# Weight slots halved in size and doubled in number, and the first loads asked for together, in an eight-core decoder trunk

## The chip, the cores and the metric

The kernel runs on all 8 cores of one Trainium2 chip. Each core works on its own piece of the sequence and never talks to another core. The metric is the device time of the slowest core in microseconds (us), one launch. A change of under 1% can hardly be told from none.

## The reference

Four layers over x of shape (2, 8192, 1024). Each layer is a token mixer (kind `i % 3`) and a gated convolution FFN, both between RMS norms that are shifted, scaled and gated by vectors computed from c:

```
mod = silu(c) @ mod_w[i] + mod_b[i]          # 6 vectors of 1024: shift, scale, gate, twice
h = rmsnorm(x, g) * (1 + sc_m) + sh_m
kind 0: u = h@w1+b1; u = a*sigmoid(gate); causal depthwise conv, 31 taps; LayerNorm; silu; @w2+b2
kind 1: causal means over windows 2/4/8/16 minus h; four 256x256 products
kind 2: B, C, v = split(h @ w_in); (B * conv3(C * v)) @ w_out
x = x + gt_m * rmsnorm(y, g')
h = rmsnorm(x, g) * (1 + sc_f) + sh_f
u = causal conv3(h @ w_up) + b;  y = (silu(gt) * v) @ w_down      # 1024 -> 2*2816 -> 1024
x = x + gt_f * rmsnorm(y, g')
```

## The kernel before, in words

A core owns 2048 positions plus 86 of history. They stay in SBUF (`xres`, channels on partitions, 8 pieces of 128 channels) through all eight stages: `STAGE = "AFBFCFAF"` (A convolution module, B pooling, C short convolution, F FFN). Each stage runs over three sub-batches `b` of about 711 positions. Everything else of changing size lives in the `arena`, 72 units that a planner hands out.

The order of all work is worked out once on the host. `make_plan` walks the big matrix products of TensorE in program order (`pw1`, `conv`, `pw2`, `up`, `dn`, `cin`, `co`) and puts background steps between them as a budget allows (`CREDIT`, `MODS_PER`, `DEBT`, `CAP`): sums of squares (`sum`), normalisation (`pre` on VectorE, `prh` on ScalarE writes the bf16 tile `h`), gate and residual (`post`), and the modulation vectors (`mld` loads 512 KB of `modw` into the arena on SyncE's queue, `mod` multiplies and adds it up on VectorE, L1415). The result is one list, `STEPS`; every engine goes through it in order and does its own part, so an engine that waits holds up all that stands behind it in the list. The planner also decides which arena place a tile gets and so which event it must wait for.

**Weights.** They lie in DRAM as f32 and are cast to bf16 on the way by DMAs that GpSimd issues (L1019). They go round a ring of `WRING = 4` slots of 2048 columns (512 KB). One load feeds one `up` or `pw1` step, half a `dn` or `cin` step, or two `pw2` or `co` steps. GpSimd issues use k when it comes to the step of use k-3 (`WDEPTH`), and only when the step that used the slot last has ended. A `dn` step is 44 matmuls (L1119, `wslot<-wdn`, two parts of 11 weight blocks) and frees both its slots at its end. A `cin` step is 48 matmuls (L1214, `wslot<-cwin`), waits for both its loads before the first matmul, and frees both at its end. An `up` step is 32 matmuls (L1105). GpSimd also multiplies the two halves of the FFN's gate (`upv`, L1029), which `dn` reads.

**The start.** SyncE asks for c, the first sub-batch of x (`ldx 0`, L950), small tables, and 16 modulation vectors (`MRING = 8` buffers). `pre 0` is the first normalised piece (L1490); each piece then has its two vectors multiplied (L1415), its scale formed (L1424, L1427), and is written by ScalarE (L1277). `pw1` (L1131) starts when all eight pieces are there and the last is masked (L1499). The second sub-batch of x (`ldx 1`) and the table `awt` are asked for after the sixteenth vector. ScalarE squares it (L1236), TensorE sums the squares (L1092). Each `pw1` result goes to DRAM (`glud<-arena`, L976) and comes back shifted (`arena<-glud`, L992) for the depthwise convolution (L1149).

**Sums.** For stages in `RUN = (1,)` the squares of y are summed piece by piece between the `dn` steps (`ysm`, L1080); elsewhere 16 matmuls (L1092) do it in one go. The pooling stage's small products are `grp` (L1197), fed by VectorE (L1623, L1632).

## Time and profile before

| | |
|---|---|
| median of 3 runs (lowest to highest) | 3259.78 us (3242.26 to 3265.42) |
| profiled execution, its own time | 3246.57 us |
| its span on the slowest core (core 6) | 3245.0 us |
| spans of the eight cores | 3208.8 to 3245.0 us |
| TensorE busy / VectorE busy / ScalarE busy / GpSimd busy | 2829.1 / 2121.8 / 1633.1 / 858.4 us |
| mean granted TensorE clock, core 6 | 0.942 |

The profiled execution lies 13.2 us under the median. Around the span there are 1.6 us. TensorE is idle for 3245.0 - 2829.1 = 415.9 us. Issuing a DMA isn't counted as busy time.

### The profile page before, as it was taken

What the parts mean: (1) busy time and instruction counts of PE and PEld (TensorE: products, weight loads), DVE (VectorE), ACT (ScalarE), POOL (GpSimd) and SP (SyncE); (2) the same over time, 40 slices, a digit from 0 to 9 for tenths busy, and PEclk for the clock granted to TensorE, in tenths of its full rate; (3) what the DMA queues carried; (4) which work ended last, traced back from release to release, by engine and by line L of the source; (5) the groups of instructions that cost most, each with busy time, mean ns of one, the idle gap of its engine ahead of it and who ended that gap; (6) DMA issues with size and microseconds to landing.
All of it is one profiled execution on the core that took longest, in us unless ns stands there. A gap on an engine that the chain in (4) does not pass through costs nothing.

```text
span 3245.0 us, 55890 instructions; the slowest of 8 cores (3208.8 to 3245.0 us)
## 1 busy us (share of the span) xinstructions
PE 2829.1 (87%) x20556; PEld 1788.6 (55%) x20556; DVE 2121.8 (65%) x2600; ACT 1633.1 (50%) x2093; POOL 858.4 (26%) x935
## 2 busy tenths in 40 slices
PE   2678599998697896999989999899998888999997
PEld 1345366655364563665555555566665555766664
DVE  3457767585786767848557677584846465748492
ACT  2435555555555555555434465454544465655452
POOL 0022223241140331414211124142421232324141
PEclk7789799999798897999999999999999998999998
DMA  8888766867366563767677775777778774666775
GB/s 212 205 201 192 178 130 103 179 122 136 60 111 129 92 106 77 117 118 137 121 157 160 157 146 105 169 129 157 128 131 159 154 141 82 110 104 106 138 136 103
DMA packets 159820, 438.01 MB, mean 135 GB/s; under 512 B 17728, under 2 KB 48448, under 8 KB 159552
## 3 DMA queue, kind: packets, MB, share of 16 engines
q0 software_dynamic: 90000, 271.10, 51.3%
q1 hardware_dynamic: 69552, 163.34, 17.2%
q8 instruction: 169, 2.77, 0.4%
q14 instruction: 99, 0.81, 0.1%
HBM read 688.40 MB, written 17.02 MB: 217 GB/s over the span
## 4 chain that ended last, share of the span: by engine, by line
PE 58%; DVE 14%; DMA 13%; issue 8%; ACT 5%; POOL 1%; DVEq 0%; SPq 0%; ACTq 0%; POOLq 0%
PE ps L1105 28%; PE ps L1119 15%; PE ps L1214 4%; PE ps L1184 4%; PE ps L1092 3%; DVE tb L1511 3%; PE ps L1131 3%; DMA wslot<-wdn 3%; DMA glud<-arena 3%; DVE arena L1472 2%; DVE arena L1415 2%; DMA wslot<-cwin 2%; DMA wslot<-wup 2%; DVE tb L1514 2%; DMA arena<-modw 2%
## 5 line engine op out<-in xcount | busy, mean ns | idle before, releaser
L1105 PE MATMUL ps<-arena,wslot 128*128 128x358 bf16 (+4 forms) x8448 | 1283.2, 313 | 47.8 <-DVE tb L1514 32.6
L1105 PEld LDWEIGHTS ps<-arena,wslot 128*128 128x128 bf16 x8448 | 822.9, 98 | 505.9 <-issue 61.3
L1029 POOL TENSOR_TENSOR arena<-tb 128x712 bf16<-128x712 f32 (+4 forms) x264 | 441.1, 1671 | 979.4 <-DVE tb L1514 719.4
L1289 ACT ACTIVATE tb<-ps,vecs_sb 128x712 f32<-128x712 f32 (+4 forms) x528 | 485.1, 924 | 393.0 <-PE ps L1105 390.4
L1119 PE MATMUL ps<-arena,wslot 128*128 128x356 bf16 (+4 forms) x4224 | 638.7, 311 | 35.6 <-DMA wslot<-wdn 22.2
L1511 DVE SCALAR_TENSOR_TENSOR tb<-ps,vecs_sb,tb 128x712 f32<-128x712 f32 (+4 forms) x528 | 493.6, 935 | 258.8 <-ACT tb L1289 257.2
L1119 PEld LDWEIGHTS ps<-arena,wslot 128*128 128x128 bf16 x4224 | 409.4, 97 | 258.4 <-issue 45.7
L1514 DVE SCALAR_TENSOR_TENSOR tb<-ps,vecs_sb,tb 128x712 f32<-128x712 f32 (+4 forms) x528 | 495.7, 939 | 56.8 <-DVE tb L1511 1.8
L1131 PE MATMUL ps<-arena,wslot 128*128 128x356 bf16 (+2 forms) x1536 | 246.0, 320 | 80.6 <-DVE arena L1499 35.3
L1490 DVE SCALAR_TENSOR_TENSOR nb<-xres,sd 128x712 f32<-128x712 f32 (+7 forms) x168 | 147.7, 900 | 247.2 <-ACT sd L1252 132.2
L1294 ACT ACTIVATE tb<-tb 128x712 f32<-128x712 f32 (+4 forms) x264 | 205.2, 777 | 174.8 <-DVE tb L1514 173.2
L1302 ACT COPY arena<-ps 128x712 f32<-128x712 f32 (+5 forms) x120 | 88.0, 733 | 379.8 <-PE ps L1119 355.7
L1415 DVE SCALAR_TENSOR_TENSOR arena<-arena,cb 128x1024 f32<-128x1024 f32 x192 | 242.4, 1278 | 30.6 <-DMA arena<-modw 30.6
L1472 DVE SCALAR_TENSOR_TENSOR arena<-arena,lvec,sd 128x712 f32<-128x712 f32 (+8 forms) x192 | 183.9, 958 | 114.4 <-ACT sd L1252 114.4
L1131 PEld LDWEIGHTS ps<-arena,wslot 128*128 128x128 bf16 x1536 | 150.5, 100 | 174.6 <-issue 91.1
L1184 PE MATMUL ps<-arena,wslot 128*128 128x356 bf16 (+3 forms) x1152 | 183.2, 319 | 34.4 <-ACT arena L1367 27.6
L1019 POOL DMA_DIRECT2D wslot<-wdn x192 | 104.3, 546 | 404.3 <-PE ps L1119 380.5
L1019 POOL DMA_DIRECT2D wslot<-wup x264 | 152.7, 579 | 206.3 <-PE ps L1184 100.1
L1214 PE MATMUL ps<-arena,wslot 128*128 128x358 bf16 (+1 forms) x1152 | 179.3, 317 | 20.8 <-DMA wslot<-cwin 18.3
L1476 DVE SCALAR_TENSOR_TENSOR xres<-arena,xres 128x712 f32<-128x712 f32 (+8 forms) x192 | 180.6, 941 | 21.9 <-DVE arena L1472 1.4
L1277 ACT ACTIVATE arena<-nb,modT,lvec 128x712 bf16<-128x712 f32 (+7 forms) x168 | 158.0, 964 | 66.2 <-DVE lvec L1427 23.8
L1092 PE MATMUL ps<-arena,onesm 128*128 128x356 bf16 (+9 forms) x720 | 129.7, 329 | 52.6 <-ACT arena L1236 36.4
(89 smaller groups left out, 2018.6 us busy)
## 6 DMA issues: line engine op xcount, KB each, us to landing
wslot<-wup POOLq DMA_DIRECT2D x264, 512.0 KB, 6.0
arena<-modw SPq DMA_DIRECT2D x192, 512.0 KB, 7.5
wslot<-wdn POOLq DMA_DIRECT2D x192, 352.0 KB, 5.7
wslot<-aw POOLq DMA_DIRECT2D x48, 512.0 KB, 8.0
arena<-glud SPq DMA_DIRECT2D x128, 185.0 KB, 6.3
wslot<-cwin POOLq DMA_DIRECT2D x48, 384.0 KB, 6.9
wslot<-aw POOLq DMA_DIRECT2D x48, 256.0 KB, 6.3
wslot<-cwout POOLq DMA_DIRECT2D x24, 256.0 KB, 7.9
```

The source lines that it names most:

```text
L1019: pool.dma_start(out=wsl[k % WRING][:, at:at + n], in_=src[:, o:o + n]).then_inc(sems[f"w{k % WRING}"], 16)
L1029: pool.tensor_tensor(out=b16u(("g", S, b, j))[:, 0:w], in0=tb[place[up, "g"][0]][:, 0:w], in1=tb[place[up, "v"][0]][:, 0:w], op=ALU.mult). ...
L1105: ins = pe.matmul(P((st, half))[:, q, 0:n + 2], lhsT=wt[:, kc * 256 + half * 128: kc * 256 + half * 128 + 128], rhs=hbuf(S, b, kc)[:, ho + ...
L1119: ins = pe.matmul(P((st, 0))[:, q, 0:n], lhsT=wt[:, (j % 11) * 128:(j % 11 + 1) * 128], rhs=g[:, q * n:(q + 1) * n], start=j == 0, stop=j ...
L1131: ins = pe.matmul(P((st, half))[:, q, 0:n], lhsT=wt[:, kc * 256 + half * 128: kc * 256 + half * 128 + 128], rhs=hbuf(S, b, kc)[:, 4 + q * ...
L1184: ins = pe.matmul(P((st, 0))[:, q, 0:n], lhsT=wt[:, wo + kc * 128:wo + (kc + 1) * 128], rhs=src[:, q * n:(q + 1) * n], start=kc == 0, stop ...
L1214: ins = pe.matmul(P((st, u))[:, q, 0:n + 2], lhsT=wt[:, o:o + 128], rhs=hbuf(S, b, kc)[:, ho + q * n:ho + q * n + n + 2], start=kc == 0, s ...
L1289: act.activation(out=two(t[:, 0:2 * n]), in_=P((st, half))[:, :, 2:n + 2], func=AF.Identity, scale=vecs[:, fdw + 88 + ch: fdw + 89 + ch], ...
L1415: dve.scalar_tensor_tensor(out=wt, in0=wt, scalar=1.0, in1=cb[:, :], op0=ALU.mult, op1=ALU.mult, accum_out=modT[:, i, t:t + 1]).then_inc(s ...
L1472: dve.scalar_tensor_tensor(out=y, in0=y, scalar=gate_of(S, kc), in1=sd[:, 0:w], op0=ALU.mult, op1=ALU.mult).then_inc(sems["nm"], 1)
L1511: dve.scalar_tensor_tensor(out=t, in0=pp[:, :, 1:n + 1], scalar=vecs[:, fdw + 44 + ch: fdw + 45 + ch], in1=t, op0=ALU.mult, op1=ALU.add).t ...
L1514: dve.scalar_tensor_tensor(out=t, in0=pp[:, :, 0:n], scalar=vecs[:, fdw + ch: fdw + ch + 1], in1=t, op0=ALU.mult, op1=ALU.add).then_inc(se ...
```

## The change: eight half-size slots, the first loads together, other plan numbers

1. The weight ring has 8 slots of 1024 columns (256 KB) in place of 4 of 2048: the same SBUF. An `up`, `pw1` step uses two (each half of its outputs has its own load and frees it when that half is done), a `dn` step three (8, 8 and 6 weight blocks, each freed as soon as it is used, by the new semaphore `dq`), a `cin` step three, a `pw2` or `co` step one. Loads are issued six uses ahead. The weights are laid out in DRAM so that each load is 128 rows of 4 KB. There are 1056 loads in place of 624 DMAs.
2. The first 16 modulation vectors have a buffer each (`MRING = 16`), all are asked for without a wait, and the second sub-batch of x and `awt` right behind them. Six vectors are multiplied before the first normalised piece.
3. `RUN = (1, 2)`: the pooling stage's squares are summed piece by piece too. Its weights (`bgl`) are asked for earlier.
4. Numbers of the planner: `CREDIT`, `MODS_PER["dn"]`, `DEBT`, `MORE`, `SPARE`, and `STORE_LAG`, by which a place that a store to DRAM still reads counts as free 15 steps later.

```diff
 STAGE = "AFBFCFAF"
+AHEAD = 3
-WRING = 4
-WDEPTH = 3
-RUN = (1,)
+WRING = 8
+WDEPTH = 6
+WCOLS = 1024
+RUN = (1, 2)
-MRING = 8
+MRING = 16
...
-        return {"dn": 1, "ya": 1, "sq": 1}
+        return {"dn": 1, "dq": 2, "ya": 1, "sq": 1}
...
-CREDIT = {"up": 0.7, "dn": 5.0, "pw1": 4.2, "conv": 2.4, "pw2": 2.2, "cin": 3.0, "co": 2.2}
-MODS_PER = {"up": 0.2, "dn": 1.0, "pw1": 0.7, "conv": 0.7, "pw2": 1.0, "cin": 0.9, "co": 0.5}
+CREDIT = {"up": 0.7, "dn": 5.0, "pw1": 3.0, "conv": 3.6, "pw2": 2.2, "cin": 3.6, "co": 2.2}
+MODS_PER = {"up": 0.2, "dn": 2.0, "pw1": 0.7, "conv": 0.7, "pw2": 1.0, "cin": 0.9, "co": 0.5}
-DEBT = -8
+DEBT = -12
+MORE = {("up", 1, 1), ("up", 1, 2), ("up", 3, 0)}
+STORE_LAG = 15
-SPARE = 4
+SPARE = 5
...
-        self.free[kind][a:a + n] = [(len(self.steps), pairs)] * n
+        at = len(self.steps) + (STORE_LAG if name[0] == "gl" else 0)
+        self.free[kind][a:a + n] = [(at, pairs)] * n
...
     load(MRING, 0)
+    p.emit(("ldx", 1))
     p.emit(("mfin", 0, 0))
-    p.emit(("pre", 0, 0, 0))
     for kc in range(KC):
-        for q in range(2):
+        for q in range(2 if kc >= AHEAD else 0):
             mod_next()
-            load(MRING, 0)
+        if kc == 0:
+            for q in range(2 * AHEAD):
+                mod_next()
+            p.emit(("pre", 0, 0, 0))
...
         elif k == "dn":
-            for a in range(2):
+            for a in range(3):
                 of[st, a] = len(uses)
-                uses.append([st, ("dn", val(st, "dn")), [("wdn", (i, st[3]), a * 1408, 1408, 0)]])
+                free = ("dn", val(st, "dn")) if a == 2 else ("dq", val(st, "dq", a + 1))
+                uses.append([st, free, [("wdn", (i, st[3]), a * WCOLS, min(WCOLS, NPAIR * 128 - a * WCOLS), 0)]])
...
-                if b > 0:
-                    e.wait_ge("mt", 16)
                 if b == 2:
                     e.wait_ge("pw", 2)
...
-                    e.wait_ge("mt", (11, 15, 16, 16)[k])
+                    e.wait_ge("mt", (8, 8, 12, 12, 16, 16, 16, 16)[k])
...
                 for j in range(NPAIR):
-                    wt = weight(st, j // 11)
+                    wt = weight(st, j // 8)
...
+                    if j in (7, 15):
+                        ins.then_inc(sems["dq"], 1)
```

SyncE's queue at the very start, before. `xres<-xin` is a sub-batch of x (the first is 710 wide, the others 712), `modw` the modulation vectors, `s_mt` counts vectors that VectorE has multiplied:

```order
L950 DMA xres<-xin 128x4x710 x2
L953 DMA vecs_sb<-vecs 128x1160
L954 DMA maskt<-mask 128x86
L955 DMA invct<-invc 128x64
L965 DMA arena<-modw 128x1024 x8
L965 DMA arena<-modw 128x1024 [waits s_mt] x8
L950 DMA xres<-xin 128x4x712 [waits s_mt]
L950 DMA xres<-xin 128x4x712
L957 DMA awt_sb<-awt 128x544
L976 DMA glud<-arena 128x711 [waits s_gl,s_gk]
```

The same place in the changed kernel:

```order
L955 DMA xres<-xin 128x4x710 x2
L958 DMA vecs_sb<-vecs 128x1160
L959 DMA maskt<-mask 128x86
L960 DMA invct<-invc 128x64
L970 DMA arena<-modw 128x1024 x16
L955 DMA xres<-xin 128x4x712 x2
L962 DMA awt_sb<-awt 128x544
L981 DMA glud<-arena 128x711 [waits s_gl,s_gk]
```

No wait is left ahead of the second sub-batch; the first store (`glud`) stands behind it as before.

ScalarE in the first `pw1` steps, before. L1329 reads a `pw1` result, L1277 writes a piece of the second sub-batch's `h`, `s_gw2` is the landing of the third store to `glud`:

```order
L1277 ACTIVATE arena<-nb,modT,lvec 128x712 [waits s_nm] x2
L1329 ACTIVATE tb<-ps,gb 128x710 [waits s_pw,s_gl]
L1277 ACTIVATE arena<-nb,modT,lvec 128x712 [waits s_gw2,s_nm]
L1277 ACTIVATE arena<-nb,modT,lvec 128x712 [waits s_mt,s_nm]
L1329 ACTIVATE tb<-ps,gb 128x710 [waits s_pw,s_gl]
L1277 ACTIVATE arena<-nb,modT,lvec 128x712 [waits s_nm] x2
L1329 ACTIVATE tb<-ps,gb 128x710 [waits s_pw,s_gl]
L1277 ACTIVATE arena<-nb,modT,lvec 128x712 [waits s_gw1,s_nm]
```

The same steps in the changed kernel:

```order
L1280 ACTIVATE arena<-nb,modT,lvec 128x712 [waits s_nm] x2
L1332 ACTIVATE tb<-ps,gb 128x710 [waits s_pw,s_gl]
L1280 ACTIVATE arena<-nb,modT,lvec 128x712 [waits s_mt,s_nm]
L1280 ACTIVATE arena<-nb,modT,lvec 128x712 [waits s_nm]
L1332 ACTIVATE tb<-ps,gb 128x710 [waits s_pw,s_gl]
L1280 ACTIVATE arena<-nb,modT,lvec 128x712 [waits s_nm] x2
L1332 ACTIVATE tb<-ps,gb 128x710 [waits s_pw,s_gl]
L1280 ACTIVATE arena<-nb,modT,lvec 128x712 [waits s_gw2,s_nm]
```

The wait for the third store has moved from the third piece to the seventh.

GpSimd where a sub-batch's `up` ends and its `dn` begins, before. `s_up`, `s_dn` and (in the changed kernel) `s_dq` say that the slot's last use has ended:

```order
L1019 DMA wslot0<-wdn 128x1408 [waits s_up]
L1029 TENSOR_TENSOR arena<-tb2,tb3 128x678 [waits s_sil,s_c2,s_xu]
L1019 DMA wslot1<-wdn 128x1408 [waits s_up]
L1019 DMA wslot2<-wdn 128x1408 [waits s_dn]
L1019 DMA wslot3<-wdn 128x1408
L1019 DMA wslot0<-wdn 128x1408 [waits s_dn]
L1019 DMA wslot1<-wdn 128x1408
```

The same place in the changed kernel:

```order
L1024 DMA wslot0<-wdn 128x1024 [waits s_up]
L1024 DMA wslot1<-wdn 128x768 [waits s_up]
L1034 TENSOR_TENSOR arena<-tb2,tb3 128x678 [waits s_sil,s_c2,s_mt]
L1024 DMA wslot2<-wdn 128x1024 [waits s_up]
L1024 DMA wslot3<-wdn 128x1024 [waits s_up]
L1024 DMA wslot4<-wdn 128x768 [waits s_dq]
L1024 DMA wslot5<-wdn 128x1024 [waits s_dq]
L1024 DMA wslot6<-wdn 128x1024 [waits s_dn]
L1024 DMA wslot7<-wdn 128x768 [waits s_dq]
```

The second `dn` step's last part (`wslot1` in both) is now asked for ahead of the last product of GpSimd, no longer behind it, and later parts wait for a third of a step, not for a whole one.

## Rows read from the trace of the kernel before

**Rows 1.** The page, part 1: busy time of each engine, share, instructions.

```profile
PE 2829.1 (87%) x20556; PEld 1788.6 (55%) x20556; DVE 2121.8 (65%) x2600; ACT 1633.1 (50%) x2093; POOL 858.4 (26%) x935
```

**Rows 2.** Waits of PE over the span: us in total, times, longest.

```profile
PE ps L1105 <- DVE tb L1514: 32.6, 17, 4.8
PE ps L1119 <- DMA wslot<-wdn: 22.2, 21, 2.0
PE ps L1214 <- DMA wslot<-cwin: 18.3, 11, 4.1
PE ps L1105 <- DMA wslot<-wup: 9.6, 10, 2.6
PE ps L1184 <- DMA wslot<-cwout: 2.7, 2, 1.5
```

**Rows 3.** Timeline of DVE, 27 to 30 us: start, us, instruction, idle before.

```profile
27.62 0.90 DVE L1490 SCALAR_TENSOR_TENSOR nb<-xres,sd 128x710 f32<-128x710 f32 x1 [7.92 <-ACT sd L1252]
28.44 1.22 DVE L1415 SCALAR_TENSOR_TENSOR arena<-arena,cb 128x1024 f32<-128x1024 f32 x1
```

**Rows 4.** Timelines of PE, SP and ACT around the second sub-batch's arrival.

```profile
57.51 0.93 SPq L950 DMA_DIRECT2D xres<-xin  x2
...
59.70 12.56 PE L1131 MATMUL ps<-arena,wslot 128*128 128x355 bf16 x64 [35.30 <-DVE arena L1499]
89.82 5.55 PE L1092 MATMUL ps<-arena,onesm 128*128 128x356 bf16 x16 [17.56 <-ACT arena L1236]
...
88.88 5.60 ACT L1236 ACTIVATE arena<-xres 128x712 bf16<-128x712 f32 x8 [21.99 <-DMA xres<-xin]
```

**Rows 5.** Windows of the start: PE, PEld, DVE, ACT, POOL busy; PEclk, DMA share, GB/s.

```profile
20.00:40.00 20.00, 4.40 (x14) 0.82 (x12) 11.74 (x25) 9.41 (x12) 0.00 (x0) 0.69 0.87 272
40.00:60.00 20.00, 0.30 (x2) 0.19 (x3) 17.38 (x40) 4.89 (x5) 2.25 (x4) 0.50 0.47 129
...
0.00:428.00 428.00, 267.51 (x2692) 157.48 (x2693) 236.84 (x338) 180.13 (x216) 65.76 (x69) 0.83 0.81 194
```

**Rows 6.** Chain and timelines, 95 to 150 us.

```profile
103.30 31.88 DMA glud<-arena
...
135.32 1.85 ACT L1277 ACTIVATE arena<-nb,modT,lvec 128x712 bf16<-128x712 f32 x2 [21.49 <-DMA glud<-arena]
...
148.24 2.23 PE L1131 MATMUL ps<-arena,wslot 128*128 128x356 bf16 x7 [23.23 <-ACT arena L1277]
```

**Rows 7.** Timelines of POOL and PE at a `dn` start, and a `cin` step.

```profile
741.75 2.20 POOL L1029 TENSOR_TENSOR arena<-tb 128x712 bf16<-128x712 f32 x1 [1.62 <-DVE tb L1514]
743.90 0.59 POOL L1019 DMA_DIRECT2D wslot<-wdn  x1
...
750.14 5.17 PE L1119 MATMUL ps<-arena,wslot 128*128 128x356 bf16 x22 [1.95 <-DMA wslot<-wdn]
...
1644.40 6.99 PE L1214 MATMUL ps<-arena,wslot 128*128 128x331 bf16 x48 [1.66 <-DMA wslot<-cwin]
```

**Rows 8.** DMA queue of the weights: whole span, then 3090 to 3165, 3170 to 3205, 2870 to 2895 us.

```profile
q0 software_dynamic: 90000, 271.10, 51.3%
q1 hardware_dynamic: 69552, 163.34, 17.2%
...
q0 software_dynamic: 2298, 8.20, 70.5%
...
q0 software_dynamic: 1530, 3.86, 68.7%
...
q0 software_dynamic: 1239, 3.03, 76.0%
```

**Rows 9.** A stretch of `up` steps; columns as in Rows 5.

```profile
2100.00:2190.00 90.00, 90.00 (x590) 57.05 (x589) 81.07 (x95) 50.68 (x60) 40.30 (x36) 1.00 0.73 127
```

**Rows 10.** End of the first pooling sub-batch: PE and ACT timelines.

```profile
843.15 4.23 PE L1092 MATMUL ps<-arena,onesm 128*128 128x331 bf16 x16
...
844.78 0.91 ACT L1321 ACTIVATE arena<-ps,bgb,vecs_sb 128x662 bf16<-128x662 f32 x1
```

More of the change, by code:

```diff
@@ L381, in chain @@
                 norm_a(S, b)
+            if (S, b) == (1, 0):
+                add(("bgl", 2, 0), 0.0)
             post(S, b)
@@ L640, in product @@
             p.emit(("ldx", 2))
-        state["budget"] = min(CAPS.get(st[0], CAP), state["budget"] + CREDIT[st[0]])
+        more = 0.5 if (st[0], st[1], st[2]) in MORE else 0.0
+        state["budget"] = min(CAPS.get(st[0], CAP), state["budget"] + CREDIT[st[0]] + more)
         state["mods"] = min(2.0, state["mods"] + MODS_PER[st[0]])
@@ L767, in weight_uses @@
         if k == "up":
[L768 removed]
+            for half in range(2):
+                of[st, half] = len(uses)
+                uses.append([st, ("up", val(st, "up", half + 1)),
+                             [("wup", (i, st[3]), half * WCOLS, WCOLS, 0)]])
         elif k == "dn":
[L770 removed]
+            for a in range(3):
                 of[st, a] = len(uses)
[L772 removed]
+                free = ("dn", val(st, "dn")) if a == 2 else ("dq", val(st, "dq", a + 1))
+                uses.append([st, free, [("wdn", (i, st[3]), a * WCOLS, min(WCOLS, NPAIR * 128 - a * WCOLS), 0)]])
         elif k == "pw1":
[L774 removed]
+            for q, half in enumerate((1, 0)):
+                of[st, half] = len(uses)
+                uses.append([st, ("pw", val(st, "pw", q + 1)), [("aw1", (s, st[3]), half * WCOLS, WCOLS, 0)]])
         elif k == "cin":
[L776 to L779 removed]
+            for u in range(3):
+                of[st, u] = len(uses)
+                uses.append([st, ("ci", val(st, "ci", u + 1)), [("cwin", (st[3],), (2 - u) * WCOLS, WCOLS, 0)]])
+        else:
             nm, sem, ix = ("aw2", "p2", (s,)) if k == "pw2" else ("cwout", "co", ())
[L781 to L789 removed]
+            of[st, 0] = len(uses)
+            uses.append([st, (sem, val(st, sem)), [(nm, ix + (st[3],), 0, WCOLS, 0)]])
     return uses, of
@@ L852, in build_program @@
     arena = sb("arena", [128, UNITS * UW], F32)
-    wsl = [sb(f"wslot{i}", [128, 2048], BF16) for i in range(WRING)]
+    wsl = [sb(f"wslot{i}", [128, WCOLS], BF16) for i in range(WRING)]
     tb = [sb(f"tb{i}", [128, TW], F32) for i in range(4)]
@@ L1099, in _ @@
                 have_h(S, b)
-                wt = weight(st)
                 for half in range(2):
+                    wt = weight(st, half)
                     free((st, half))
@@ L1105, in _ @@
                             ins = pe.matmul(P((st, half))[:, q, 0:n + 2],
-                                            lhsT=wt[:, kc * 256 + half * 128: kc * 256 + half * 128 + 128],
+                                            lhsT=wt[:, kc * 128:(kc + 1) * 128],
                                             rhs=hbuf(S, b, kc)[:, ho + q * n:ho + q * n + n + 2],
@@ L1125, in _ @@
                 have_h(S, b)
-                wt = weight(st)
                 for half in (1, 0):
+                    wt = weight(st, half)
                     free((st, half))
@@ L1131, in _ @@
                             ins = pe.matmul(P((st, half))[:, q, 0:n],
-                                            lhsT=wt[:, kc * 256 + half * 128: kc * 256 + half * 128 + 128],
+                                            lhsT=wt[:, kc * 128:(kc + 1) * 128],
                                             rhs=hbuf(S, b, kc)[:, 4 + q * n:4 + q * n + n],
@@ L1183, in _ @@
                     for q in range(2):
-                        ins = pe.matmul(P((st, 0))[:, q, 0:n], lhsT=wt[:, wo + kc * 128:wo + (kc + 1) * 128],
+                        ins = pe.matmul(P((st, 0))[:, q, 0:n], lhsT=wt[:, kc * 128:(kc + 1) * 128],
                                         rhs=src[:, q * n:(q + 1) * n], start=kc == 0, stop=kc == KC - 1)
@@ L1205, in _ @@
                 have_h(S, b)
-                weight(st, 0)
-                weight(st, 1)
                 for u in range(3):
+                    wt = weight(st, u)
                     free((st, u))
                     for kc in range(KC):
-                        wt = weight(st, kc // 4)
-                        o = (kc % 4) * 384 + (2 - u) * 128
                         for q in range(2):
-                            ins = pe.matmul(P((st, u))[:, q, 0:n + 2], lhsT=wt[:, o:o + 128],
+                            ins = pe.matmul(P((st, u))[:, q, 0:n + 2], lhsT=wt[:, kc * 128:(kc + 1) * 128],
                                             rhs=hbuf(S, b, kc)[:, ho + q * n:ho + q * n + n + 2],
@@ L1683, in prep_shared @@
     ci = np.asarray(inp["c_in_w"], f)[0].reshape(KC, 128, 3, KC, 128)
-    sh["cwin"] = np.ascontiguousarray(ci.transpose(3, 1, 0, 2, 4)).reshape(KC, 128, 3072)
+    sh["cwin"] = np.ascontiguousarray(ci.transpose(3, 1, 2, 0, 4)).reshape(KC, 128, 3072)
     co = np.asarray(inp["c_out_w"], f)[0].reshape(KC, 128, KC, 128)
```

27 lines of the change are left out of this document (4 added, 23 removed).

## The prediction

> **What bounds the kernel now.** I read the page's busy times first: TensorE is busy 2829.1 us [rows 1] of the 3245.0 us span, the next engine (VectorE) 2121.8. So the end is set by TensorE's matmuls, which the change leaves alone but for their order, and by the 415.9 us in which it waits. Then I read TensorE's waits by releaser over the whole span [rows 2]. What the change aims at is there in two kinds. First, waits for weights: 22.2 (`dn`), 18.3 (`cin`), 9.6 (`up`) and 2.7 us (`co`), together 52.8 us in many small pieces of 1 to 4 us. Second, three long waits in the first 150 us: 35.30 us before the first `pw1` matmul, 17.56 us for the sum of the second sub-batch [rows 4], 23.23 us for its normalised pieces [rows 6]. The sum of these three is 76.1 us. The reader is to see in each case who released the wait, since only a wait that a load ends last can be mended by a load that comes earlier.
>
> **Part 1, the first pieces.** VectorE's first piece starts at 27.62, when the root is ready, and only then come the vectors, 1.22 us each with the next one 1.14 us later [rows 3]. The change puts six of them ahead of the root, while VectorE waits 7.92 us [rows 3], so up to 6 x 1.14 = 6.8 us leave the chain that ends at the first `pw1` matmul. Whether they are there in time: ahead of the sixth lie c (0.52 MB), the first sub-batch (128 x 8 x 710 x 4 B = 2.91 MB), the tables (0.67) and six vectors (3.15), 7.25 MB. At the 272 GB/s of the 20 to 40 us window [rows 5] that is 26.7 us; with a little start-up 28, so the sixth product ends about 29.3 and the first piece starts 1.7 us later than now. Net 5 us; bounds 0 (the sixth vector lands at 34) and 6.8.
>
> **Part 2, the second sub-batch.** It is asked for at 57.51 now and its squares start at 88.88 [rows 4], 21.99 of that spent waiting for it. In the changed kernel it stands right behind the sixteenth vector with no wait, so the stretch from 40 to 60 us, in which the DMA engines are busy only 0.47 [rows 5], gets used. Ahead of its end lie 12.5 + 2.9 = 15.4 MB, at 272 GB/s 57 us, with the first halves of the `pw1` weights mixed in about 62. The first two `pw1` steps now start at 59.70 - 5 = 54.7 and take 12.56 [rows 4], until 67.3; the squares take 5.60 [rows 4] and end at 67.6. Of the 17.56 us about 1 is left: 16.5 gained. Bounds: 5 (the load lands at 73) and 17.56.
>
> **Part 3, the third store.** The 23.23 us wait [rows 6] goes back to ScalarE, which stood 21.49 us for one store of 31.88 us, queued on SyncE's queue behind the third sub-batch's 2.9 MB. That load is still asked for right before it, so the store stays as slow. But by the planner's new places the third piece no longer waits for it; the seventh does, two `pw1` steps further on (64 matmuls at the 6.99 / 48 = 0.146 us of rows 7, 9.3 us). Everything there is 21.5 us earlier: the store goes out at 82 and lands by 114; the seventh piece's turn is near 102, so the wait is 12 us and not 21.5. Gain 10. Bounds 0 (store slower still) and 23. Start together: 5 + 16.5 + 10 = 32 us, between 10 and 47.
>
> **Part 4, weights in `dn` and `cin`.** In `dn`, both halves of a step are freed at its end, so the loads of the next but one step have one step as lead, 44 matmuls at 0.146 us [rows 7] = 6.4 us, against a landing of 6.2 us (asked for at 743.90, used at 750.14). At a `dn` start it is tighter: the load at 743.90 stood behind GpSimd's last product (741.75, 2.20 us) and TensorE waited 1.95 us for it at 750.14 [rows 7]. In the changed kernel a part is freed every third of a step, and seven parts (some 50 weight blocks of two matmuls, 0.29 us, = 15 us) lie between the freeing of a slot and the use of the new load; all of the second step's parts are asked for ahead of GpSimd's last product. `cin` waits for both loads before its first matmul (1.66 us at 1644.40 [rows 7], up to 4.1 [rows 2]); in thirds the lead is seven parts of 16 matmuls = 16 us. A lead of 15 us takes in all but the slowest landings. Of 22.2 + 18.3 + 2.7 = 43.2 us I take 90%, 39 us. For `up` the lead in time stays three steps, and VectorE is busy 81.07 of 90 us there [rows 9], so what TensorE doesn't wait for weights it may wait for VectorE, as in the 32.6 us of rows 2: of 9.6 us I take 5. Sum 44 us; bounds 20 (the waits pass to VectorE and ScalarE) and 52.8.
>
> The added cost is GpSimd's: 1056 - 624 = 432 more issues of 0.59 us [rows 7] = 255 us, on an engine busy 858.4 us [rows 1]. In `up` an issue stands ahead of each product, where GpSimd waits for VectorE, 1.62 us in the row of 741.75 [rows 7]; that covers one more issue. If the cover is gone, the last product of each of 12 sub-batches comes 0.59 us later: 7 us lost at most, I take 0. The DMA engines' price: the weight queue costs 0.705 x 75 x 16 / 8.20 = 103 engine-us per MB where loads are 512 KB, 0.687 x 35 x 16 / 3.86 = 100 where they are 352 KB and 0.760 x 25 x 16 / 3.03 = 100 where over half of the loads are 256 KB [rows 8]. It goes by bytes, and the bytes are the same; I take 0. Against this stands a rule of the Trainium skill ("DMA: Bandwidth & Descriptors", section "Anatomy of one DMA"): a DMA costs about 2.0 us fixed plus its bytes over 436 GB/s, most of the fixed part being completion latency. As a latency it would make a half land 0.6 us sooner than a whole, an estimate from that page, which favours the change; as occupancy it would be the last rival below.
>
> **Part 5, pooling.** The 16 sum matmuls run from 843.15 to 847.4, while ScalarE's last square is done at 844.78 + 0.91 = 845.7 [rows 10]. Summed piece by piece, only two matmuls (0.5 us) follow it: 1.2 us for each of three sub-batches, 4 us. Bounds 0 and 8. The earlier pooling weights I take at 0, since the first product then waits for VectorE's chain. The planner's other numbers move background steps by a step or two; I see no reason for either sign and take 0, with 15 us either way in the range.
>
> **The sum.** 32 + 44 + 4 = 80 us off the profiled 3246.6: 3166.6. The median of the runs shown lies 13.2 us above the profiled execution, so 3179.8, rounded to **3180 us**, -2.4%.
>
> **The rivals.**
> *The first stage is bound by its transfers.* For: the DMA engines are busy 0.81 of the first 428 us [rows 5], 347 us; take 32 us away and the share is 0.88, with weights, vectors and the round trip through DRAM in one crowd, and round trips that get longer. Against: in the window where the gain is made the share is 0.47 [rows 5]. Then of 32 us only 10 stay: 3202 us.
> *The weight waits change owner.* For: VectorE at 90% in `up` [rows 9]. Against: in `dn` and `cin`, with most of the 52.8 us, it has slack. Then of 44 us 15 stay: 3209 us.
> *The planner gains more.* Places under a store are avoided, so more waits like the 21.49 us go; 35 us more: 3145 us.
> *Half-size loads cost as much as whole ones: slower.* If a load takes the queue's engines a time of its own whatever its size, the weight queue's share of 51.3% [rows 8] grows by 1056/624 to 86.8%; with the other queue's 17.2% it is 104%, and the kernel is bound by transfers. It decides from (100 - 17.2) / 51.3 x 624 = 1007 loads on. Time 3245 x 1.04 + 1.6 + 13.2 = 3390 us. The three costs per MB in rows 8 speak against it. This is what the 2.0 us of that page of the Trainium skill would do if the queue, and not only the waiter, paid it; the rows so far don't agree.
>
> **How the numbers follow.** Forecast 0.60 (3150 to 3210 by its bounds), transfers bound the start 0.15, waits change owner 0.10, the planner gains more 0.11, slower 0.04. The range takes in the first four with 15 us of the planner's either way: 3135 to 3222. About 1% (33 us, 3227) is what a measurement of this kernel can tell from no change. Faster by over 1% 0.88, within 1% 0.08 (the two middle rivals together), slower 0.04.
>
> **What would show each step.** Part 1: the first L1138 matmul at 53 to 57 us. Part 2: the second sum's wait under 5 us. Part 3: ScalarE's wait for a store near 12 us, at the seventh piece. Part 4: TensorE's waits for `wslot` under 10 us in total, the weight queue's share within 3 points of 51.3%, L1024 issues 1056. Part 5: TensorE's first matmul after the pooling products 1 to 2 us earlier. The prediction is wrong if the waits of VectorE and ScalarE in TensorE's list grow by as much as those for weights fall, or if the weight queue's share rises toward 80%.

## The result and the profile after

The changed kernel takes 3159.91 us (median of 4 executions, 3159.53 to 3189.01), the one before 3253.8 on the same chip: ratio 0.9722, 95% interval [0.9664, 0.9779]. In a second comparison it was 0.9719 [0.9699, 0.9739]. That is -2.8%; the forecast was -2.4% (3180 us). The profiled execution took 3159.57 us, span 3158.0, against 3246.6 and 3245.0 before. Ratios here compare undisturbed executions; where a kernel had too few of them for a ratio, its profiled execution's time stands instead.

The page after: busy times (as [rows 1]), then the two DMA queues (as [rows 8], whole span).

```profile
PE 2824.8 (89%) x20556; PEld 1790.1 (57%) x20556; DVE 2119.9 (67%) x2600; ACT 1631.5 (52%) x2091; POOL 1085.1 (34%) x1367
...
q0 software_dynamic: 152208, 271.12, 58.3%
q1 hardware_dynamic: 69552, 163.34, 17.7%
```

TensorE's busy time is the same within 4.3 us, so the gain is in its idle time: 415.9 before, 3158.0 - 2824.8 = 333.2 now. Two things differ from what I expected. POOL's busy time grew by 226.7 us for 432 more issues, 0.52 us each: the page does count the issuing of a DMA by GpSimd as busy, and the sentence on that ahead of the prediction is wrong. And the weight queue's share is 58.3% for the same 271.1 MB.

TensorE's waits after, over the span (as [rows 2]; us in total, times, longest):

```profile
PE ps L1203 <- DVE arena L1626: 38.3, 14, 6.9
PE ps L1110 <- DVE tb L1517: 31.5, 24, 4.8
PE ps L1138 <- DVE arena L1502: 30.9, 1, 30.9
PE ps L1138 <- ACT arena L1280: 27.5, 1, 27.5
...
PE ps L1156 <- DMA arena<-glud: 22.5, 5, 8.6
PE ps L1097 <- ACT arena L1239: 20.8, 7, 19.5
...
PE ps L1217 <- DVE arena L1659: 14.9, 13, 1.6
...
PE ps L1124 <- DMA wslot<-wdn: 1.8, 2, 1.5
```

The waits for `wslot` fell from 52.8 us to 2.1 (the last row and 0.3 us at L1190), and VectorE's last product in `up` (L1517, L1514 before) didn't take them over: 31.5 against 32.6. In `cin` (L1217) there is now a wait for VectorE of 14.9 us in 13 pieces; the experiments with weights alone and with run and lag have 1.0 us there, so it comes with the planner's other numbers and not with the slots. But the second sub-batch's first `pw1` matmul still waits for ScalarE, 27.5 us where it was 23.2. That is the step of the forecast that failed. The start after: TensorE (start, us, instruction, idle before), then ScalarE, VectorE and SyncE's queue (answers to [rows 3, 4, 6]):

```profile
55.95 11.54 PE L1138 MATMUL ps<-arena,wslot 128*128 128x355 bf16 x64 [30.93 <-DVE arena L1502]
...
68.41 0.46 PE L1097 MATMUL ps<-arena,onesm 128*128 128x356 bf16 x2 [0.22 <-ACT arena L1239]
...
72.59 29.40 PE L1138 MATMUL ps<-arena,wslot 128*128 128x355 bf16 x192 [0.27 <-ACT tb L1332]
129.44 1.05 PE L1138 MATMUL ps<-arena,wslot 128*128 128x356 bf16 x3 [27.45 <-ACT arena L1280]
```

```profile
66.10 5.61 ACT L1239 ACTIVATE arena<-xres 128x712 bf16<-128x712 f32 x8 [3.64 <-DMA xres<-xin]
...
127.22 1.86 ACT L1280 ACTIVATE arena<-nb,modT,lvec 128x712 bf16<-128x712 f32 x2 [26.66 <-DVE nb L1493]
...
95.35 1.71 DVE L1493 SCALAR_TENSOR_TENSOR nb<-xres,sd 128x712 f32<-128x712 f32 x2 [0.24 <-issue]
122.78 1.23 DVE L1418 SCALAR_TENSOR_TENSOR arena<-arena,cb 128x1024 f32<-128x1024 f32 x1 [25.73 <-DMA arena<-modw]
...
75.71 0.34 SPq L981 DMA_DIRECT2D glud<-arena  x1
76.15 5.56 SPq L955 DMA_DIRECT2D xres<-xin  x2
94.74 4.91 SPq L997 DMA_DIRECT2D arena<-glud  x4
99.80 0.97 SPq L981 DMA_DIRECT2D glud<-arena  x1
100.87 8.14 SPq L970 DMA_DIRECT2D arena<-modw  x2
```

The chain of the same stretch has the two links that matter:

```profile
75.71 18.91 DMA glud<-arena
...
100.87 21.82 DMA arena<-modw
```

Read backwards: TensorE at 129.44 waits for ScalarE's piece, this for VectorE's, and VectorE stands 25.73 us in front of a product with a vector. The vector was asked for at 100.87, since SyncE's queue is in order: the way back of the store issued at 75.71 stood ahead of it (18.91 us, next to the third sub-batch's 2.9 MB of 76.15), and once issued it took 21.82 us. The wait has changed its object, a vector in place of the store of [rows 6], and not its size. The windows say why both are slow (as [rows 5]):

```profile
20.00:40.00 20.00, 5.02 (x15) 0.96 (x14) 15.70 (x35) 10.92 (x14) 1.20 (x2) 0.72 1.01 343
40.00:60.00 20.00, 4.05 (x16) 2.17 (x17) 13.83 (x32) 3.99 (x5) 3.17 (x6) 0.52 1.03 243
60.00:80.00 20.00, 18.39 (x115) 10.53 (x113) 8.66 (x14) 13.55 (x16) 3.17 (x6) 1.00 1.04 210
80.00:100.00 20.00, 20.00 (x134) 12.85 (x132) 15.02 (x25) 9.29 (x11) 4.22 (x8) 1.00 1.04 200
100.00:130.00 30.00, 2.55 (x17) 1.37 (x15) 6.78 (x12) 3.34 (x5) 1.05 (x2) 0.62 0.96 220
```

The DMA engines are full (share 0.96 to 1.04) from 20 to 130 us; from 40 to 60 it was 0.47 before [rows 5]. Over the first 428 us the share is 0.88 and was 0.81.

### The profile page after: what moved, and what is told of

The parts are those of the page before. It is cut to its first block, busy times and chain, and to the rows that moved or that the text cites. A ratio compares the mean times of both kernels' runs of the same rounds, so it can differ in the third digit from the quotient of the medians.

```text
span 3158.0 us, 57384 instructions; the slowest of 8 cores (3137.3 to 3158.0 us)
## 1 busy us (share of the span) xinstructions
PE 2824.8 (89%) x20556; PEld 1790.1 (57%) x20556; DVE 2119.9 (67%) x2600; ACT 1631.5 (52%) x2091; POOL 1085.1 (34%) x1367
## 3 DMA queue, kind: packets, MB, share of 16 engines
q0 software_dynamic: 152208, 271.12, 58.3%
HBM read 688.40 MB, written 17.02 MB: 223 GB/s over the span
## 4 chain that ended last, share of the span: by engine, by line
PE 61%; DVE 17%; issue 9%; ACT 6%; DMA 5%; SPq 1%; DVEq 0%; POOL 0%; ACTq 0%; POOLq 0%
PE ps L1110 29%; PE ps L1124 18%; PE ps L1190 4%; PE ps L1138 4%; DVE tb L1514 3%; DVE arena L1475 3%; PE ps L1097 2%; DVE arena L1418 2%; PE ps L1217 2%; DMA glud<-arena 2%; PE ps L1156 1%; DVE tb L1517 1%; DMA arena<-modw 1%; ACT arena L1280 1%; ACT tb L1292 1%
## 5 line engine op out<-in xcount | busy, mean ns | idle before, releaser
L1110 PE MATMUL ps<-arena,wslot 128*128 128x358 bf16 (+4 forms) x8448 | 1272.5, 311 | 33.0 <-DVE tb L1517 31.5
L1514 DVE SCALAR_TENSOR_TENSOR tb<-ps,vecs_sb,tb 128x712 f32<-128x712 f32 (+4 forms) x528 | 493.2, 934 | 246.9 <-ACT tb L1292 244.4
L1517 DVE SCALAR_TENSOR_TENSOR tb<-ps,vecs_sb,tb 128x712 f32<-128x712 f32 (+4 forms) x528 | 495.6, 939 | 56.7 <-DVE tb L1514 1.8
L1024 POOL DMA_DIRECT2D wslot<-wup x528 | 292.9, 556 | 203.5 <-PE ps L1124 102.8
L1138 PE MATMUL ps<-arena,wslot 128*128 128x356 bf16 (+2 forms) x1536 | 248.4, 323 | 71.5 <-DVE arena L1502 30.9
L1024 POOL DMA_DIRECT2D wslot<-wdn x288 | 155.4, 542 | 297.9 <-PE ps L1124 282.9
L1138 PEld LDWEIGHTS ps<-arena,wslot 128*128 128x128 bf16 x1536 | 151.4, 100 | 166.6 <-issue 81.5
L1190 PE MATMUL ps<-arena,wslot 128*128 128x356 bf16 (+3 forms) x1152 | 187.2, 325 | 23.3 <-ACT arena L1370 22.8
L1217 PE MATMUL ps<-arena,wslot 128*128 128x358 bf16 (+1 forms) x1152 | 175.8, 311 | 18.3 <-DVE arena L1659 14.9
L1479 DVE SCALAR_TENSOR_TENSOR xres<-arena,xres 128x712 f32<-128x712 f32 (+8 forms) x192 | 174.2, 907 | 21.7 <-DVE arena L1475 0.9
L1156 PE MATMUL ps<-arena 128*32 128x356 bf16 (+2 forms) x3072 | 141.5, 344 | 41.8 <-DMA arena<-glud 22.5
```

Of the source, the lines that this page charges most:

```text
L1024: pool.dma_start(out=wsl[k % WRING][:, at:at + n], in_=src[:, o:o + n]).then_inc(sems[f"w{k % WRING}"], 16)
L1110: ins = pe.matmul(P((st, half))[:, q, 0:n + 2], lhsT=wt[:, kc * 128:(kc + 1) * 128], rhs=hbuf(S, b, kc)[:, ho + q * n:ho + q * n + n + 2], ...
L1138: ins = pe.matmul(P((st, half))[:, q, 0:n], lhsT=wt[:, kc * 128:(kc + 1) * 128], rhs=hbuf(S, b, kc)[:, 4 + q * n:4 + q * n + n], start=kc ...
L1190: ins = pe.matmul(P((st, 0))[:, q, 0:n], lhsT=wt[:, kc * 128:(kc + 1) * 128], rhs=src[:, q * n:(q + 1) * n], start=kc == 0, stop=kc == KC - 1)
L1217: ins = pe.matmul(P((st, u))[:, q, 0:n + 2], lhsT=wt[:, kc * 128:(kc + 1) * 128], rhs=hbuf(S, b, kc)[:, ho + q * n:ho + q * n + n + 2], st ...
L1514: dve.scalar_tensor_tensor(out=t, in0=pp[:, :, 1:n + 1], scalar=vecs[:, fdw + 44 + ch: fdw + 45 + ch], in1=t, op0=ALU.mult, op1=ALU.add).t ...
```

## The experiments

Milestones make the parts comparable: the start of a step's first matmul, median of the eight cores, worked out from the records of each profiled execution, as us earlier (-) or later (+) than in the kernel before. "both" is start and weights, "run+lag" adds the two planner items of the experiment of that name, "x2 first" has the third sub-batch earlier, "mods late" the vectors held back, "split" is the kernel before with each large load as two.

```
step (before, us)        start weights   both run+lag changed x2 first mods late  split
pw1 first        59.5     -3.9    +0.6   -3.3    -3.2    -4.0     -3.7      -3.1   -0.4
pw1 third step   94.3    -22.8    -1.3  -22.4   -21.6   -21.1    -19.8     -20.3    0.0
pw1 2nd sub-b.  147.7    -16.5    +0.9  -12.1   -18.9   -18.7    -24.4     -42.0   +0.4
first up        427.3    -12.6    +3.3   -7.9   -13.8   -16.8    -22.0     -20.7   +3.5
first cin      1623.1    -17.7   -16.6  -27.3   -36.5   -41.7    -46.1     -49.4   +6.7
up 5, 2nd      2077.8    -19.8   -36.0  -46.1   -55.1   -64.5    -68.6     -65.4   +6.3
pw1, stage 6   2416.0    -18.4   -40.4  -48.6   -61.4   -66.3    -70.9     -66.2   +6.9
up, stage 7    2696.8    -16.0   -38.7  -46.0   -66.9   -71.5    -77.0     -55.7   +8.7
end            3227.9    -15.3   -45.2  -53.2   -73.4   -77.5    -82.8     -58.0   +9.1
```

A second execution of the changed kernel lies within 2.3 us of the column "changed" in every row, so differences of 2 or 3 us here say nothing.

**The start alone**, in the kernel before: vectors and tokens asked for at once, four whole slots and the planner as before.

```diff
+AHEAD = 3
...
-MRING = 8
+MRING = 16
...
+    p.emit(("ldx", 1))
...
-                if b > 0:
-                    e.wait_ge("mt", 16)
...
```

> The kernel before with the start of the changed one alone (16 vector buffers, second sub-batch and table behind them, six vectors first); weights in four whole slots and the planner's numbers as before. In the changed kernel the first FFN stage starts 16.8 us earlier than before (median of the eight cores). Theory (the start is worth what arrives at the first FFN stage, the rest of it is lost at a modulation vector that is late on SyncE's queue): 12 to 22 us off before, ratio 0.993 to 0.996. Rival (the start is worth the forecast 32 us and the weights' part ate some of it): 28 to 36 us off, ratio 0.989 to 0.991.

Measured: 0.9956 [0.992, 0.9991]. TensorE at the start and ScalarE's wait:

```profile
56.19 11.94 PE L1132 MATMUL ps<-arena,wslot 128*128 128x355 bf16 x64 [31.71 <-DVE arena L1500]
...
134.31 7.24 PE L1132 MATMUL ps<-arena,wslot 128*128 128x356 bf16 x32 [33.74 <-ACT arena L1278]
...
118.47 1.85 ACT L1278 ACTIVATE arena<-nb,modT,lvec 128x712 bf16<-128x712 f32 x2 [29.86 <-DMA glud<-arena]
```

Without the planner's new places the third piece still waits for its store, 29.86 us where it was 21.49 [rows 6]. Of the 22.8 us that stand at the third `pw1` step, 15.3 are left at the end. So the start is worth some 15 us (0.44% of 3254 is 14), half of the forecast 32.

**The eight half slots alone**, start and planner as before.

```diff
-WRING = 4
-WDEPTH = 3
+WRING = 8
+WDEPTH = 6
+WCOLS = 1024
...
```

> The kernel before with the eight half-size slots alone; start and planner's numbers as before. Theory (TensorE's waits for wslot, 52.8 us, go and nearly all reach the end): 40 to 55 us off, ratio 0.983 to 0.988. Rival (part of them changes owner, and the planner's numbers did the rest of the 77 to 91 us): 15 to 30 us off, ratio above 0.990.

Measured: 0.9844 [0.9818, 0.987]. Its only waits for `wslot`:

```profile
PE ps L1110 <- DMA wslot<-wup: 1.9, 3, 1.1
```

So 50 us of waits are gone and 45.2 us of them reach the end; the table shows them from the first FFN on, with 3 us lost in the first stage, where the DMA engines are busiest; the split kernel below loses 3.5 there, but executions alone differ by up to 2.3.

**Start and weights, the planner's numbers and pooling sums as before.**

```diff
-RUN = (1, 2)
+RUN = (1,)
...
-DEBT = -12
+DEBT = -8
...
-STORE_LAG = 15
+STORE_LAG = 0
...
```

> The changed kernel with the planner's numbers, the stores' lag and the pooling stage's sums as before: start and weights together. Theory (start 17, weights 50): 60 to 72 us off before, ratio 0.978 to 0.982, so that the planner's numbers and the pooling sums hold 15 to 25 us of the change. Rival (they hold nothing, as forecast but for 4 us): 80 to 90 us off, ratio 0.972 to 0.975.

Measured: 0.9804 [0.9766, 0.9841]; the whole change has 0.9722 and 0.9719. The two parts give 53.2 us together, 7.3 less than alone (60.5), and what I had costed at 4 + 0 us is worth 24.

**Third sub-batch right behind the second**, in the changed kernel, its wait for TensorE gone.

```diff
-                if b == 2:
-                    e.wait_ge("pw", 2)
-                for q in range(2):
+                for q in range(2 if b < 2 else 0):
...
+                    for q in range(2):
+                        sync.dma_start(out=xres[:, 4 * q:4 * q + 4, CB[2]:CB[3]],
...
```

> The changed kernel, only the third sub-batch of x asked for right behind the second one and the tap table, ahead of all stores. Theory (what is left of the wait before the second sub-batch's pw1 steps, 27 us at 129 us, comes from the order on SyncE's queue: the 2.9 MB stand just ahead of the second store's way back, and the vectors behind): that wait falls under 12 us and the kernel gains 10 to 20 us on the changed one. Rival (the DMA engines are full from 20 to 100 us, share 1.0, so the same bytes earlier only push the rest later): the second sub-batch and the first stores land later by the 10 us that 2.9 MB take, and the kernel is within 5 us of the changed one or slower.

Measured: profiled execution 3155.94 us, no ratio. TensorE:

```profile
106.94 16.18 PE L1139 MATMUL ps<-arena,wslot 128*128 128x355 bf16 x96 [17.74 <-DVE arena L1545]
124.65 4.99 PE L1139 MATMUL ps<-arena,wslot 128*128 128x356 bf16 x32 [1.53 <-ACT arena L1281]
```

The 27.5 us are 1.5, and 17.74 us appear three `pw1` steps earlier: there VectorE stands 17.39 us for a vector (`modw`), which is now behind 2.9 MB more. In its windows the DMA share is 1.00, 1.02, 1.03 and 0.98 from 20 to 100 us. The wait was handed on to the vectors, and about 5 us of the gain remain by the milestones.

**Each load of over 1024 columns as two DMAs**, in the kernel before, the slots as they were. Its `pw2` and `co` loads bring only half of their columns, so it leaves out half of those weights (9.4 MB less).

```diff
+    for u in uses:
+        u[2] = [(nm, ix, o + h * (n // 2), n // 2, at + h * (n // 2)) for nm, ix, o, n, at in u[2]
+                for h in range(2 if n > 1024 else 1)]
```

> The kernel before with every weight load of over 1024 columns cut into two DMAs of half its columns into the same slot (1176 DMAs in place of 624); ring, frees and plan as before. Theory (small loads are dearer for the DMA engines, 58.3% share after against 51.3% before for the same bytes, but that is paid where nobody waits, but for 3 us in the first stage): weight queue's share 56 to 60%, time within 8 us of before, ratio 0.998 to 1.003. Rival (half-size loads cost on the path, and the smaller slots gain in spite of it): 15 us or more slower, ratio above 1.005.

Measured: 0.9981 [0.9957, 1.0006], weight queue 55.5% for 261.7 MB. The same with all columns brought (`n // 2 if n > 1024 else n`):

> The kernel before, with the same four whole slots and the same order; only each load of over 1024 columns is issued as two DMAs of half the columns into the same slot (1104 or so DMAs, all columns brought). It prices small rows by themselves. Theory (a load costs the DMA engines more per MB when its rows are 4 KB of f32 and not 8 KB, by about 10%, and most of that lies off the path): the weight queue's share rises from 51.3% to 56 to 58% and the time is 3 to 15 us longer than the kernel before (ratio 1.001 to 1.005), with TensorE's waits for wslot up from 55 to 60 to 80 us. Rival (small loads cost nothing more, the higher share in the changed kernel comes from deeper queueing alone): share 51 to 52.5%, time within 3 us. Second rival (halves land sooner, so it gains): waits for wslot under 50 us and ratio under 0.999.

Measured: profiled execution 3255.07 us, beside 3242.53 to 3258.45 for the kernel before; no ratio. Queue and waits:

```profile
q0 software_dynamic: 169488, 271.13, 56.6%
```

```profile
PE ps L1108 <- DMA wslot<-wup: 20.7, 20, 5.2
...
PE ps L1122 <- DMA wslot<-wdn: 18.7, 17, 3.7
...
PE ps L1217 <- DMA wslot<-cwin: 10.3, 8, 2.1
```

The price per MB is confirmed: 0.566 x 3253.5 x 16 / 271.13 = 109 engine-us, against 0.513 x 3245.0 x 16 / 271.10 = 98 before, with no other change. The waits for weights are in sum what they were (54.0 us with 4.3 for `co`, 52.8 before; `up` has 11 us more and `cin` 8 less), so my 60 to 80 was wrong, and the second rival too: two halves in place of a whole, in the same slots, mend nothing. The table has +9 us at the end for one execution, the timed ratio of its sister spans -14 to +2 us, with less to bring. That it costs up to 9 us is likely; its size isn't settled.

**Parts freed only at the end of the step**, in the changed kernel.

```diff
-                free = ("dn", val(st, "dn")) if a == 2 else ("dq", val(st, "dq", a + 1))
+                free = ("dn", val(st, "dn"))
...
-                uses.append([st, ("ci", val(st, "ci", u + 1)), [("cwin", (st[3],), (2 - u) * WCOLS, WCOLS, 0)]])
+                uses.append([st, ("ci", val(st, "ci")), [("cwin", (st[3],), (2 - u) * WCOLS, WCOLS, 0)]])
```

> The changed kernel with all three parts of a dn or cin step freed only when the whole step has ended. Theory (what counts is that more of the ring lies between freeing and use; with eight slots and three parts a step the lead is still over one step and the loads of the step after the next stand ahead of GpSimd's last product): waits for wslot 2 to 12 us, at most 10 us of the gain lost, ratio 0.972 to 0.976. Rival (the early freeing is what removed the waits): waits for wslot back to 25 to 45 us, ratio 0.980 to 0.987.

Measured: 0.975 [0.9722, 0.9779], waits for `wslot`:

```profile
PE ps L1124 <- DMA wslot<-wdn: 2.5, 2, 2.0
...
PE ps L1110 <- DMA wslot<-wup: 0.6, 1, 0.6
```

The freeing part by part isn't what took the waits away. Eight slots with six loads ahead do it by themselves. The milestones end 5.2 us later, but 4.4 us of that stand already at the first `up`, ahead of every `dn` and `cin`, where this edit changes nothing; so of the early freeing under 1 us can be seen. What the eight slots bring is still two things at once: smaller loads, and better filled slots. A `dn` load of 1408 columns left 640 of a slot's 2048 empty, so four slots held two `dn` steps and eight hold 8/3, and six loads ahead are two steps where three were one and a half. No run separates the two; that the split in whole slots gained nothing speaks for the second.

**Run and lag**: start, weights, and of the planner only the piecewise sums and the 15 steps.

```diff
-RUN = (1,)
+RUN = (1, 2)
-STORE_LAG = 0
+STORE_LAG = 15
```

> The changed kernel's start and its eight half-size slots, with the planner's numbers as before except for two: the pooling sums of the second and third pooling are done piece by piece as well, and an arena unit freed by a store to DRAM counts as free only 15 steps later. It splits the 25 us which the planner's part is worth (0.9722 for the whole change against 0.9804 without that part). Theory (piece by piece sums and the lag carry it, since they remove waits at places one can name): ratio 0.972 to 0.976. Rival (the credits, the modulation share, the debt and the three steps with more carry it, as they spread the background steps): ratio 0.979 to 0.982. A ratio of 0.976 to 0.979 would say that both carry part.

Measured: 0.9756 [0.9716, 0.9796], inside the theory's 0.972 to 0.976; the interval alone doesn't exclude the rival, the milestones do: 20.2 of the 24.3 us are there. TensorE's waits on core 0, without the two items:

```profile
PE ps L1203 <- DVE arena L1626: 43.6, 16, 6.9
...
PE ps L1166 <- POOL arena L1050: 23.1, 2, 17.4
...
PE ps L1156 <- DVE arena L1524: 7.3, 2, 5.0
```

and with them:

```profile
PE ps L1203 <- DVE arena L1626: 37.7, 14, 6.6
...
PE ps L1156 <- DVE arena L1524: 15.9, 2, 15.3
...
PE ps L1166 <- POOL arena L1050: 8.9, 2, 6.1
```

L1166 is the sum at the end of the convolution, which waits for GpSimd's last pieces: 14.2 us less, in both attention stages. 8.6 us of that come back in the convolution (L1156) as a wait for VectorE; the rest of the gain is spread over many rows. That the lag is behind it shows in GpSimd's own waits on core 0. Without the two items it stands for landings of stores, and with them this row is gone:

```profile
POOL arena L1050 <- DMA glud<-arena: 29.6, 2, 22.0
```

Of the 20.2 us, 5.9 are there at the first `up`, before any pooling step, where the pooling sums have no part. The second attention stage (from `pw1`, stage 6, to `up`, stage 7) gives 5.5 us by itself where it lost 2.6. The piecewise sums can be read between the first `grp` and the next `up` of each pooling sub-batch: 34.0, 30.2 and 29.2 us before, 33.8, 28.6 and 27.5 in the changed kernel, 3.5 us together (forecast 4). So most of the planner's part is the lag, by subtraction: neither item ran alone. How credits, debt and modulation numbers share the last 4 us wasn't tried.

**Vectors from the 17th on held back to the 12th product**, in the changed kernel, so that the second sub-batch's first products don't stand behind one.

```diff
-        while mods and state["mods"] >= 1.0 and state["budget"] > -4:
+        while p.now >= 12 and mods and state["mods"] >= 1.0 and state["budget"] > -4:
...
-        load(3, 12)
+        if p.now >= 9:
+            load(3, 12)
```

> The changed kernel with the modulation vectors from the 17th on taken only from the 12th product on (their loads from the 9th on, and only as far as the planner asks), so that VectorE meets none of them between the second sub-batch's pieces. Theory (the 27 us wait before the second sub-batch's pw1 steps is VectorE standing 25.7 us before a vector that was asked for late on SyncE's queue): the wait falls under 10 us, the second sub-batch starts at 100 to 112 us in place of 129, and 10 to 20 us of that reach the end. Rival (the DMA engines are full from 20 to 120 us and the round trip of the stores through DRAM holds the stage anyway): the wait moves to a store or to the first conv and under 6 us reach the end.

Measured: 0.9765 [0.972, 0.981]. The wait is gone where it was, and back a little further on:

```profile
103.47 5.00 PE L1139 MATMUL ps<-arena,wslot 128*128 128x356 bf16 x32 [0.92 <-ACT arena L1281]
...
122.19 0.75 PE L1098 MATMUL ps<-arena,onesm 128*128 128x356 bf16 x2 [6.97 <-ACT arena L1240]
128.86 0.75 PE L1098 MATMUL ps<-arena,onesm 128*128 128x356 bf16 x2 [5.92 <-ACT arena L1240]
```

```profile
88.45 4.02 SPq L982 DMA_DIRECT2D glud<-arena  x1
121.28 1.85 SPq L998 DMA_DIRECT2D arena<-glud  x4
```

The second sub-batch starts 42 us earlier than before the change (23 earlier than in the changed kernel), and at the first FFN 4 of the 23 are left: the store of 88.45 is now the slow one, and its way back goes out at 121.28. So one late vector isn't what binds the first stage. Full engines alone aren't either: the store of 88.45 takes 32.7 us, and from 100 to 130 us the DMA share is 0.82. At the seventh stage the kernel is 16 us behind the changed one, with which it was level at the start of stage 6. On core 1 most of that is one wait within the `pw1` steps of stage 6, which the changed kernel doesn't have:

```profile
2387.41 8.18 PE L1139 MATMUL ps<-arena,wslot 128*128 128x328 bf16 x48 [12.22 <-ACT tb L1333]
```

ScalarE had stood 20.08 us there for the landing of a store to `glud`, in spite of the lag of 15 steps. Holding the vectors back changed the plan and so the places; that this put the tile under that store is likely and wasn't tried. With the third sub-batch moved as well:

> As the kernel with the late modulation vectors, and the third sub-batch of x asked for right behind the second and the tap table. Theory (both waits gone, no big load between a store and its way back): 15 to 25 us off the changed kernel. Rival (as the DMA engines are full, the early third sub-batch holds up the first stores instead): no better than the late vectors alone, or worse by up to 10 us.

Measured: 0.9747 [0.9718, 0.9775], no better than the changed kernel, so the theory's 15 to 25 us are missed. The wait for ScalarE in stage 6 is there again, 13.49 us.

**The third sub-batch first and the changed kernel, once more, on one chip.**

> The changed kernel with the third sub-batch's load right behind the second one's and the tables, beside the changed kernel in the next run, on the same chip. The question is whether 5 us that the first execution showed are real. Theory (the wait before the second sub-batch's first products falls from 27.5 to 2 us, 18 us of it come back as a wait for the third group of vectors, the remaining 5 last to the end): ratio 0.0010 to 0.0025 under the changed kernel's. Rival (the DMA engines are full until 130 us, so the order of the loads changes nothing at the end): ratios within 0.001 of each other.

> The changed kernel itself once more, unchanged, as the partner of the run with the third sub-batch first. Both theories expect 0.970 to 0.975 of the kernel before, as first measured (0.9722 [0.9664, 0.9779]).

Measured: 0.9708 [0.9686, 0.973] and 0.9719 [0.9699, 0.9739]. The executions compared are 3150.77, 3154.28, 3154.56, 3154.97 against 3155.06, 3156.08, 3160.87, 3161.54 us. The difference of 0.0011 is what the theory asked for, and the intervals overlap widely; but all four executions lie below all four, and the milestones of the first execution had 5.3 us. I take about 4 us (0.13%) as likely and not as shown. It is the fastest version measured.

## Why the prediction was right, and where it was wrong

The time was 0.6% under the forecast and inside the range, partly because two misses cancel: the start gave 15 us in place of 32, the planner's part 24 in place of 4. That the sum came out so near is luck. The bounds of the parts add up to 3152 to 3230 us (107.8 and 30 us off 3259.8), and not to the 3150 to 3210 that I gave; the time lies in both.

*Part 1.* The first L1138 matmul is at 55.95 us (forecast 54.7; 53 to 57 allowed), 3.75 earlier than [rows 4]: 5 forecast. The vectors came later than I took, and VectorE's first piece moved from 27.62 to 30.83 us.

*Part 2, right.* The second sum waits in pieces of 0.2 us for ScalarE's squares, whose load ended 3.64 us after ScalarE was free. At the third `pw1` step 21.1 us are gained, 5 + 16.5 forecast.

*Part 3, the step that failed.* I said the wait for the third store would move to the seventh piece and shrink to 12 us, gain 10. The wait did leave the store, but the time didn't leave the path: 27.45 us in place of 23.23. I had let everything come 21.5 us earlier and the third store go out at 82. It went out at 99.80, against 103.30 [rows 6], since on SyncE's queue it stood behind the way back of the second store. I had taken the queue at this place as holding a store and a load; it also held the vector of the next product, behind the way back of a store that lasted 18.91 us. And I took the spare DMA time of the window from 40 to 60 us (0.47) as free; Part 2 spent it, and from there to 130 us the engines were full. The first rival, "bound by its transfers", had this mechanism (at 0.15), and expected 10 of the 32 us to stay; 15 did. Moving the third load or the vectors handed the wait to the next transfer each time, which supports the rival rather than a single misplaced vector. How much of it is the engines' rate and how much the chain of round trips on one queue stays open: the share over the first 428 us is 0.88 and not 1.

*Part 4, right in mechanism.* Waits for `wslot` under 10 us: 2.1. The end gained 45.2 us by the slots alone and 37.9 on top of the start; 44 forecast. The waits didn't change owner, the rival at 0.10: in TensorE's whole list (core 6 before, core 1 after) those for VectorE and ScalarE together went from 280.9 to 272.2 us (VectorE 13.2 more, ScalarE 21.9 less). Of the two reasons I gave, a longer lead is borne out and the early freeing isn't needed. The cost of more issues at 0 holds as far as it can be seen. The DMA price at 0 doesn't: 98 engine-us per MB became 109, the share 58.3% and not within 3 points of 51.3%. I had concluded from three windows of 25 to 75 us, at 103, 100 and 100 engine-us per MB, that it goes by bytes; they were too few to show a tenth, and the split of all loads does. Its cost to the end is 0 to 9 us: from 411 us on the DMA share is 0.75, so there is room outside the first stage. The last rival's full price, 86.8% and 3390 us, is excluded. The 432 more loads added (0.583 x 3158.0 - 0.513 x 3245.0) x 16 = 2823 engine-us, 6.5 per load or 0.4 us on each of 16 engines; the 552 more of the split kernel added 5.1 per load or 0.3. The Trainium skill ("DMA: Bandwidth & Descriptors", section "Anatomy of one DMA") gives 2.0 us fixed for a DMA, most of it completion latency. The trace agrees in kind: set against that figure, 0.3 to 0.4 us of occupancy is a fifth or less.

*Part 5.* Pooling 3.5 us for 4. The planner's other numbers, taken at 0 with 15 either way, gave about 20: the rival "the planner gains more" (35 us, at 0.11) with half its size. I had named its mechanism myself, units still under a store handed out too early, and then gave the term 0 for lack of a sign. The waits for GpSimd at the end of the convolution were in the list of TensorE's waits before the change, and I didn't cost them:

```profile
PE ps L1159 <- POOL arena L1045: 21.5, 2, 15.3
```

The sum by the runs: start 15, weights 38 (on top of it), piecewise sums 3 to 4, lag and the rest 21, together 77.5 on the median core, where the forecast had 32, 44, 4 and 0. The slowest core gained more, 87.0 us, since in the kernel before it stood 17 us above the median core and in the changed one 8.

## What to carry to other kernels

Weights in twice the slots of half the size take away the small waits for loads nearly whole (52.8 to 2.1 us) when loads run several parts ahead. The moment of freeing doesn't do that, and neither does cutting the loads alone; what is left is how many steps the slots hold when they are filled, which no run here separates from the smaller loads in such a ring. Where a load is brought forward into an idle window of the DMA engines, add up what all later transfers of that stage need and look at each in-order queue for what stands behind the next round trip: once the engines are full, earlier requests mostly choose which transfer is late (17 to 27 us moved here, about 5 gained). Where a planner hands out buffers, count a buffer under a store as free only when the store has landed in the trace; that was worth more here than its other numbers. A fixed lag is only a guess at the landing: with the vectors held back, a wait of 20 us for a store was there in spite of it.
